# Projecting dt and three tiles pair by pair as chunks of w_ada land, and sending the gate's chunks through the weight slots

## The chip, the cores and the metric

One Trainium2 chip, eight cores, one program. The sequence of 2048 rows is cut in windows: core c computes the last 256 rows of its own window (the first 256 (c + 1) rows, with zeros ahead of them), and nothing is exchanged. The time is that of the slowest core, in microseconds on the device, as the median over several executions. TensorE is called PE, VectorE DVE, ScalarE ACT, GpSimd POOL, and SyncE, which issues most transfers, SP.

## The reference

One layer. c gives, through one matrix w_ada, a shift, a scale and a gate, each of 1024 numbers. The layer norm of x is scaled and shifted to h, h is projected, and two branches (attention, and a scan over state) are merged, projected and added to x with the gate.

```python
shift, scale, gate = jnp.split(jax.nn.silu(c) @ w_ada + b_ada, 3, axis=-1)
h = standardize(x) * (1.0 + scale[:, None, :]) + shift[:, None, :]
q, k, v, g_attn, z, xbc, dt_raw, g_merge = split_columns(h @ w_in, IN_WIDTHS)
...
xbc = jax.nn.silu(causal_depthwise_conv(xbc, conv_w, conv_b))
dt = jax.nn.softplus(dt_raw.astype(jnp.float32) + dt_bias.astype(jnp.float32))
...
res = DEEPNORM_ALPHA * x + gate[:, None, :] * out
return standardize(res) * ln_g + ln_b
```

## The kernel before

**Blocks and tiles.** The 2048 rows of a core go in four blocks of 512. In a block the kernel makes h transposed (8 row groups k of 128 channels by 512 tokens, split in a high and a low part for an exact product), then tiles of the projection xbc: four groups g of tiles t = 0, 2, 3, 4, 5 (t = 1 in the last block only). TILES lists them in order; TILES[0] to TILES[4] are group 0 of block 0. A tile is 8 x 3 matmuls (`three`, lines 632 to 636: high x high, high x low, low x high) of 128 x 512. After block 3 come attention, branches and output. dt, a narrow projection of 32 heads (64 columns with both parts), goes first: `project_dt`, line 666, 16 matmuls.

**What follows a tile.** ACT: `conv_in` (line 1092: first tap into a conv slot, and three columns of history), later `conv_tanh` (1117). DVE: `conv_taps` (1458: three taps), `conv_gate` (1505). PE: `turn` (682: four transposes into the one bank bank_x, once the tile is gated and the bank emptied), DVE: `take` (1512: empties the bank). PE turns tile n - 2 behind tile n (`turning`, 199). Three slots hold the conv output: `conv_in` of a tile waits until the tile three slots earlier is turned (1099 to 1102). Four PSUM banks (ubank) take the products in turn; one is free again when its tile is gated.

**dt.** ACT copies half of the product (`move_dt`), DVE adds (`join_dt`), ACT does `softplus` (1029: four functions and two table loads), DVE `decay_parts` and `cumulate`, ACT `decay_weights`, DVE `dt_weights`, PE `turn_dt` (706), DVE `take_dt`. In block 0 softplus stands ahead of the loop over tiles on ACT, decay_parts and cumulate on DVE too, and turn_dt behind TILES[2] (`TAKE_DT[0] = 2`).

**Weights.** LOADS orders all weight tiles (512 KB each; dt's 128 KB). SP loads tile l in slot l % 5 once the slot's last tile is used up (`load`, 507), so about five tiles ahead. ACT copies the high part three loads ahead of its use (`next_split`, `split`, 951), POOL subtracts the low part. In block 0 both parts are also stored to memory and read back by the other blocks as 2 x 512 KB; from TILES[18] on other weights are split and stored on the way (`pre_load`, `pre_store`).

**The start.** x of block 0 (2 MB, one transfer) lands, DVE takes statistics and scales it, PE transposes it. w_ada is laid out as six chunks of 2 MB, 512 columns by 8 rows k of 128. Chunks 0, 2, 1, 3 hold shift and scale, 4 and 5 the gate. The product with silu(c) is no matmul: every row is multiplied by its silu (DVE a chain of four or five rows in place, ACT three or four rows with `ada_scaled`, added up by POOL with `ada_add`), all is added to one row, and PE sums over the partitions with `ada_sums` (607: four matmuls of one column). After chunks 0 and 2 `ada_half` gives shift and scale for k = 0 to 3, after 1 and 3 for k = 4 to 7. ACT applies them (`h_full`, 975), DVE copies the high part (`h_high`), POOL or DVE subtracts the low part. The gate's two chunks are loaded by SP behind load 3, over memory of block 1's h, multiplied by ACT in tiles 1 to 5 (`GATE_ROWS`), summed by POOL in tiles 2 to 7 (`GATE_SUMS`), and by PE at tile 9.

## Time and profile before

| | us |
|---|---|
| median of three executions | 939.94 (937.55 to 992.17) |
| the profiled execution | 940.87 |
| its span on the slowest core, core 4 | 939.1 |
| spans of the other seven cores | 929.1 to 938.8 |
| PE busy on core 4 | 874.3 |
| DVE, ACT, POOL busy | 614.3, 390.5, 376.2 |

The span runs from the first to the last instruction of a core; the time of an execution has 1.8 us more around the longest of them. A timeline row gives start, duration, engine, line of the kernel, operation, the tile written <- the tiles read, the shapes, a count of merged instructions, and in brackets how long the engine was idle before and what ended that. Matmuls are pipelined: the rows of neighbours overlap, and the distance between starts is what one costs. A matmul of two float32 operands that are not split stands as two records. "PEclk" is the clock granted to PE as a share of 2.4 GHz.

### The profile page before, as it was taken

What the parts mean: (1) busy time and instruction counts of PE and PEld (TensorE: products, weight loads), DVE (VectorE), ACT (ScalarE), POOL (GpSimd) and SP (SyncE); (2) the same over time, 40 slices, a digit from 0 to 9 for tenths busy, and PEclk for the clock granted to TensorE, in tenths of its full rate; (3) what the DMA queues carried; (4) which work ended last, traced back from release to release, by engine and by line L of the source; (5) the groups of instructions that cost most, each with busy time, mean ns of one, the idle gap of its engine ahead of it and who ended that gap; (6) DMA issues with size and microseconds to landing.
All of it is one profiled execution on the core that took longest, in us unless ns stands there. A gap on an engine that the chain in (4) does not pass through costs nothing.

```text
span 939.1 us, 13346 instructions; the slowest of 8 cores (929.1 to 939.1 us)
## 1 busy us (share of the span) xinstructions
PE 874.3 (93%) x4888; PEld 738.8 (79%) x4888; DVE 614.3 (65%) x1164; ACT 390.5 (42%) x711; POOL 376.2 (40%) x211
## 2 busy tenths in 40 slices
PE   0378999999999999999999999999999999899995
PEld 0357877877877877877877898888888799899995
DVE  4876785558766768776666733774775764745744
ACT  2446744443433442433442443433524523535551
POOL 1653775412224412223310573361561551534672
PEclk9678999999999999999999999999999999999998
DMA  9889966599986798886745456365464469486461
GB/s 263 270 259 329 287 216 230 158 281 319 304 262 228 246 296 310 304 287 222 233 148 181 136 177 227 115 188 191 134 206 155 146 204 313 146 265 214 130 224 45
DMA packets 63376, 207.63 MB, mean 221 GB/s; under 512 B 6192, under 2 KB 15696, under 8 KB 61776
## 3 DMA queue, kind: packets, MB, share of 16 engines
q1 hardware_dynamic: 54944, 202.56, 66.4%
q10 hardware_dynamic: 8368, 4.23, 1.7%
q8 instruction: 39, 0.64, 0.3%
q14 instruction: 25, 0.20, 0.1%
HBM read 165.83 MB, written 40.93 MB: 220 GB/s over the span
## 4 chain that ended last, share of the span: by engine, by line
PE 82%; DVE 8%; DMA 5%; ACT 2%; issue 2%; POOL 1%; SPq 1%; DVEq 0%; ACTq 0%
PE ubank L634 21%; PE ubank L636 20%; PE ubank L635 20%; PE bank_o L703 5%; DMA w_raw<-w_tiles 4%; PE bank_x L689 3%; PE ubank L735 2%; PE ubank L733 2%; PE ubank L734 2%; PE bank_y L801 1%; DVE th L1346 1%; DMA xn<-x 1%; PE bank_y L604 1%; DVE conv L1474 1%; PE bank_o L796 1%
## 5 line engine op out<-in xcount | busy, mean ns | idle before, releaser
L634 PE MATMUL ubank<-h_hi,w_hi 128*128 128x512 f32 (+3 forms) x944 | 347.1, 368 | 1.8 <-DVE conv L1509 1.5
L636 PE MATMUL ubank<-h_hi,w_lo 128*128 128x512 f32 (+3 forms) x944 | 336.9, 357 | 0.0
L635 PE MATMUL ubank<-h_lo,w_hi 128*128 128x512 f32 (+3 forms) x944 | 336.1, 356 | 0.0
L1908 POOL TENSOR_TENSOR w_lo<-w_raw,w_hi 128x1024 fp32r<-128x1024 f32 x88 | 210.6, 2404 | 262.3 <-ACT w_hi L960 262.2
L634 PEld LDWEIGHTS ubank<-h_hi,w_hi 128*128 128x128 f32 x944 | 178.7, 189 | 28.6 <-issue 3.1
L635 PEld LDWEIGHTS ubank<-h_lo,w_hi 128*128 128x128 f32 x944 | 178.9, 189 | 25.9 <-issue 2.6
L636 PEld LDWEIGHTS ubank<-h_hi,w_lo 128*128 128x128 f32 x944 | 178.5, 189 | 26.2
L1474 DVE SCALAR_TENSOR_TENSOR conv<-ubank,prm,conv 128x509 f32<-128x509 f32 (+2 forms) x192 | 143.7, 749 | 38.2 <-ACT hist L1115 31.9
L1110 ACT ACTIVATE conv<-ubank,prm 128x512 f32<-128x512 f32 x64 | 49.8, 778 | 206.3 <-PE ubank L636 206.3
L1918 POOL TENSOR_TENSOR pre_lo<-pre_raw,pre_hi 128x1024 fp32r<-128x1024 f32 x18 | 43.3, 2407 | 148.6 <-ACT pre_hi L969 148.6
L960 ACT ACTIVATE w_hi<-w_raw 128x1024 fp32r<-128x1024 f32 x88 | 92.1, 1054 | 25.1 <-DMA w_raw<-w_tiles 16.1
L1469 DVE TENSOR_TENSOR conv<-conv,edge 128x3 f32<-128x3 f32 x48 | 10.6, 222 | 92.3 <-ACT conv L1110 71.6
L1923 POOL TENSOR_TENSOR h_lo<-hf,h_hi 128x512 fp32r<-128x512 f32 x28 | 37.8, 1349 | 60.8 <-DVE h_hi L1329 60.8
L634 PE MATMUL ubank<-ys_hi,w_hi 128*128 128x256 f32 x192 | 58.2, 303 | 0.5 <-DVE ys_lo L1783 0.5
L636 PE MATMUL ubank<-ys_hi,w_lo 128*128 128x256 f32 x192 | 54.2, 282 | 0.0
L635 PE MATMUL ubank<-ys_lo,w_hi 128*128 128x256 f32 x192 | 54.2, 282 | 0.0
L703 PE MATMUL bank_o<-xw,btok 128*128 128x512 f32 x112 | 50.7, 592 | 0.0
L1121 ACT ACTIVATE ubank<-conv 128x512 f32<-128x512 f32 x64 | 38.5, 602 | 23.3 <-DVE conv L1474 23.2
L1474 DVE SCALAR_TENSOR_TENSOR bc<-ubank,prm,bc 128x509 f32<-128x509 f32 (+3 forms) x60 | 41.7, 695 | 9.7 <-ACT hist L1115 7.7
L1509 DVE SCALAR_TENSOR_TENSOR conv<-ubank,conv 128x512 f32<-128x512 f32 x64 | 43.6, 681 | 2.0 <-ACT ubank L1121 2.0
L1540 DVE TENSOR_TENSOR xw<-bank_x,tokw 128x512 f32<-128x512 f32 (+1 forms) x64 | 39.4, 615 | 7.9 <-PE bank_x L689 7.9
L689 PE MATMUL bank_x<-ident,conv 128*128 128x128 f32 x256 | 38.3, 272 | 0.3 <-DVE xw L1540 0.3
(239 smaller groups left out, 1317.1 us busy)
## 6 DMA issues: line engine op xcount, KB each, us to landing
w_raw<-w_tiles SPq DMA_DIRECT2D x88, 512.0 KB, 3.9
w_hi<-w_parts SPq DMA_DIRECT2D x78, 512.0 KB, 5.9
w_lo<-w_parts SPq DMA_DIRECT2D x78, 512.0 KB, 7.1
ada_w<-w_ada SPq DMA_DIRECT2D x12, 1024.0 KB, 17.4
w_parts<-w_hi SPq DMA_DIRECT2D x20, 512.0 KB, 4.0
w_parts<-w_lo SPq DMA_DIRECT2D x20, 512.0 KB, 5.5
pre_raw<-w_tiles SPq DMA_DIRECT2D x18, 512.0 KB, 5.3
w_parts<-pre_hi SPq DMA_DIRECT2D x18, 512.0 KB, 8.5
```

Source lines behind the costliest of these rows:

```text
L634: pe.matmul(out_ap, a_hi, m_hi, start=first, stop=False)
L635: pe.matmul(out_ap, a_hi, m_lo, start=False, stop=False)
L636: return pe.matmul(out_ap, a_lo, m_hi, start=False, stop=last)
L689: mm = pe.transpose(bank_x[:, P * c:P * c + P], src[:, P * c:P * c + P], ident[:, :])
L703: mm = pe.matmul(bank_o[:, :], btok[:, pair, c, :], xw[:, c, :], start=(c == 0), stop=(c == n - 1))
L960: act.activation(w_hi[:, l % SLOTS, 0:n], w_raw[:, l % SLOTS, 0:n], ACT.Copy).then_inc(*hi_ready.done())
L1110: act.activation(conv_slot(key)[:, lo:T], bank[:, lo:T], ACT.Identity, scale=par("conv_w", 4 * ct + 3), bias=par("conv_b", ct)).then_inc(* ...
L1474: ins = dve.scalar_tensor_tensor(out[:, at:T], bank[:, at + w - 3:T + w - 3], par("conv_w", 4 * ct + w), out[:, at:T], ALU.mult, ALU.add)
L1509: dve.scalar_tensor_tensor(part, ubank[UNIT[key] % UBANKS][:, lo:T], 1.0, part, ALU.add, ALU.mult).then_inc(*gated.done())
L1540: ins = dve.tensor_tensor(view(xw[:, 0:n, ch]), src[:, 0:n], wide(tokw[:, b % 2, 0:n, pair], n), ALU.mult)
L1908: pool.tensor_tensor(w_lo[:, l % SLOTS, 0:n], w_raw[:, l % SLOTS, 0:n], w_hi[:, l % SLOTS, 0:n].bitcast(F32), ALU.subtract).then_inc(*lo_r ...
L1918: pool.tensor_tensor(pre_lo[:, s, :], pre_raw[:, s, :], pre_hi[:, s, :].bitcast(F32), ALU.subtract).then_inc(*prelo_ready.done())
```

## The change

w_ada's columns are laid out anew: chunk i = 0 to 3 holds 256 columns of shift and the same 256 of scale, so each gives two rows k of h (a pair). The rest:

- x of block 0 comes in four transfers of 128 rows, each with its own semaphore; DVE scales two of them and ACT two (with a bias nmr = -mean / std).
- Each chunk comes in four transfers, and between the chunks come loads 1, 2, 3, so that dt's weights and those of TILES[0] to [2] land along with them. DVE chains six of the eight rows in a PSUM bank, PE takes the other two as matmuls of one column (`ada_rows`), then `ada_sums`; `ada_pair` adds both and the bias.
- ACT copies h's high part too, POOL subtracts the low part for k = 0 to 5, DVE for 6 and 7.
- PE projects what a pair allows: dt, TILES[0] and TILES[1] pair by pair, TILES[2] rows 0 to 5 and then 6 and 7. Turning of TILES[1] and TILES[2] both stand behind TILES[4], and so does turn_dt (`TAKE_DT[0] = 4`); TILES[0] is still turned at n = 2.
- ACT does softplus(0) after conv_in(TILES[1]); DVE decay_parts and cumulate around the gate of TILES[0].
- The gate's 4 MB are eight loads of two rows each in the ring of weight slots, one behind each tile t = 3 of blocks 1 and 2; ACT multiplies them in place, POOL adds them up, PE sums them behind tile 1 of the last block.
- SP loads x of block 1 behind load 5, when all of block 0's x is transposed.

```diff
-GATE_ROWS = {1: range(0, 2), 2: range(2, 5), 3: range(5, 8), 4: range(8, 12), 5: range(12, 16)}
-GATE_SUMS = {2: range(0, 2), 3: range(2, 5), 4: range(5, 7), 5: range(7, 9), 6: range(9, 11), 7: range(11, 14)}
-TAKE_DT = [2] + [1] * (NB - 2) + [0]
+GATE_LOAD = {("x", 1 + i // GROUPS, i % GROUPS, 3): i for i in range(KT)}
+STAGED = 3
+TAKE_DT = [STAGED + 1] + [1] * (NB - 2) + [0]
...
+            if key in GATE_LOAD:
+                loads.append(("ga", GATE_LOAD[key]))
...
+ADA_PE = (0, 4)
+ADA_DVE = (1, 2, 3, 5, 6, 7)
 def turning(n):
-    key = due(n, 3 if TILES[n][1] == LAST and TILES[n][3] == 3 else 2)
-    if key and (key[3] == 1 or key[1] == LAST and TILES[n][3] == 2):
-        return None
-    return key
+    if n == STAGED:
+        return []
+    keys = [due(m, 3 if TILES[m][1] == LAST and TILES[m][3] == 3 else 2) for m in ((n - 1, n) if n == STAGED + 1 else (n,))]
+    return [key for key in keys if key and key[3] != 1 and not (key[1] == LAST and TILES[n][3] == 2)]
...
-                sp.dma_start(xn[:, :, :], x[T * b:T * b + T, :].rearrange("(t p) d -> p t d", p=P)
-                             ).then_inc(*x_landed.done())
+                for tt in range(NT):
+                    row = T * b + P * tt
+                    sp.dma_start(xn[:, tt, :], x[row:row + P, :]).then_inc(*x_landed[tt].done())
             def load_ada(n):
-                for half in range(2):
-                    rows = slice(KT // 2 * half, KT // 2 * (half + 1))
+                parts = len(ada_landed[n])
+                for part in range(parts):
+                    rows = slice(KT // parts * part, KT // parts * (part + 1))
                     sp.dma_start(ada_w[n][:, rows, :], w_ada[n].rearrange("p (k n) -> p k n", n=T)[:, rows, :]
-                                 ).then_inc(ada_landed[n][half], 16)
+                                 ).then_inc(ada_landed[n][part], 16)
...
-            for n in ADA_ORDER[0:3]:
+            load_ada(0)
+            load(0)
+            for n in range(1, STAGED + 1):
+                load(n)
                 load_ada(n)
-            load(0)
-            load_ada(ADA_ORDER[3])
-            for l in range(1, NL):
+            for l in range(STAGED + 1, NL):
                 store(l - STORE_LAG)
                 load(l)
-                if l == 3:
-                    sp.wait_ge(ada_sum, 3)
-                    sp.wait_ge(ada_summed, 3)
-                    for n in ADA_ORDER[4:6]:
-                        load_ada(n)
+                if l == STAGED + 2:
+                    sp.wait_ge(*ht_filled.at(KT))
+                    load_x(1)
+                if l == STAGED + 3:
                     sp.dma_start(maskb[:, :], kmask).then_inc(mask_landed, 16)
...
+            def ada_rows(i):
+                for k in ADA_PE:
+                    pe.wait_ge(ada_landed[i][k // 2], 16)
+                pe.wait_ge(*ada_taken.at(i))
+                for t in range(4):
+                    for k in ADA_PE:
+                        pe.matmul(bank_o[:, 8 * i + t:8 * i + t + 1], ada_w[i][:, k, P * t:P * t + P],
+                                  silu_c[:, k:k + 1], start=(k == ADA_PE[0]), stop=(k == ADA_PE[-1]))
...
             def ada_turn(i):
-                n = ADA_ORDER[i]
+                ada_rows(i)
                 pe.wait_ge(ada_sum, i + 1)
-                ada_sums(ubank[3 - n % 2], 4 * n, th[:, i % 2, :])
-            pe.wait_ge(const_landed, 48)
-            pe.wait_ge(*xn_ready.at(NT))
-            for k in range(4):
-                turn_h(0, k, sbank[k])
-            for i in range(3):
-                ada_turn(i)
-            for k in range(4, KT):
-                pe.wait_ge(*hf_ready.at(2 * (k - 3)))
-                turn_h(0, k, sbank[k % 4])
-            ada_turn(3)
+                ada_sums(bank_o, 8 * i + 4, th[:, i % 2, :])
+            def first_turn(k):
+                if k >= 3:
+                    pe.wait_ge(*hf_ready.at(2 * (k - 2)))
+                turn_h(0, k, sbank[k % 3])
...
+            pair = lambda i: range(2 * i, 2 * i + 2)
+            pe.wait_ge(const_landed, 48)
+            pe.wait_ge(setup_dve, 1)
+            pe.wait_ge(*xact_ready.at(1))
+            pe.wait_ge(*xn_ready.at(NT))
+            for k in range(3):
+                first_turn(k)
+            ada_turn(0)
+            first_turn(3)
+            first_turn(4)
+            project_dt(0, pair(0))
+            project(TILES[0], 0, 0, pair(0))
+            ada_turn(1)
+            project(TILES[1], 0, 0, pair(0))
+            first_turn(5)
+            first_turn(6)
+            project_dt(0, pair(1))
+            for tile in TILES[0:2]:
+                project(tile, 0, 0, pair(1))
+            ada_turn(2)
+            first_turn(7)
+            project_dt(0, pair(2))
+            for tile in TILES[0:2]:
+                project(tile, 0, 0, pair(2))
+            ada_turn(3)
+            project(TILES[2], 0, 0, range(6))
+            project_dt(0, pair(3))
+            for tile in TILES[0:3]:
+                project(tile, 0, 0, pair(3))
             for b in range(NB):
                 for p, key in enumerate(block_tiles(b)):
                     n = TILE[key]
                     g, t = key[2:]
-                    project(key, b, OWN0 - 4 if t == 1 else 0)
-                    if turning(n):
-                        turn(turning(n))
+                    if n >= STAGED:
+                        project(key, b, OWN0 - 4 if t == 1 else 0)
+                    if b == 0 and p == TAKE_DT[b]:
+                        turn_dt(b)
+                    for tile in turning(n):
+                        turn(tile)
                     if due(n, 3) and due(n, 3)[3] == 5:
                         accumulate(*due(n, 3)[1:3])
-                    if p == TAKE_DT[b]:
+                    if b and p == TAKE_DT[b]:
                         turn_dt(b)
-                    if b == 0 and p == 9:
-                        pe.wait_ge(*tok_ready.at(1))
+                    if b == LAST and p == 1:
+                        pe.wait_ge(*tok_ready.at(NB))
                         for a in (4, 5):
                             pe.wait_ge(*gate_summed.at((KT - 1) * (a - 3)))
-                            ada_sums(bank_s, S_ADA + 4 * (a - 4), gate_part[:, a - 4, :])
+                            ada_sums(bank_s, S_ADA + 4 * (a - 4), gate_part[a - 4][:, :])
...
+                if LOADS[l][0] == "ga":
+                    i = LOADS[l][1]
+                    act.wait_ge(*w_landed[l % SLOTS].at(LANDED[l]))
+                    for r in range(2):
+                        row = w_raw[:, l % SLOTS, T * r:T * r + T]
+                        k = 2 * (i % 4) + r
+                        act.activation(row, row, ACT.Copy, scale=silu_c[:, k:k + 1]).then_inc(*scaled_ready.done())
+                    return
...
+            act.wait_ge(*xbias_ready.at(1))
+            for tt in (2, 3):
+                ins = act.activation(xn[:, tt, :], xn[:, tt, :], ACT.Identity, scale=rstd[:, 0, tt:tt + 1],
+                                     bias=nmr[:, tt:tt + 1])
+            ins.then_inc(*xact_ready.done())
...
+            for i in range(4):
+                act.wait_ge(*adam_ready.at(i + 1))
+                for k in (2 * i, 2 * i + 1):
+                    h_full(0, k, sbank[k % 3])
+                    act.wait_ge(*hf_ready.at(2 * k + 2))
+                    act.activation(h_hi[0][:, k, :], hf[:, k % 2, :], ACT.Copy).then_inc(*hhi_ready.done())
+                if i < 2:
+                    split(2 + i)
...
-            softplus(0)
             for b in range(NB):
                 for p, key in enumerate(block_tiles(b)):
                     n = TILE[key]
                     if former and gate_first(n):
                         conv_tanh(TILES[n - 1])
...
+                    if n == 1:
+                        softplus(0)
                     if former and not gate_first(n):
                         conv_tanh(TILES[n - 1])
...
+                dve.wait_ge(ada_summed, i + 1)
+                dve.tensor_tensor(cols(ada[:, 0:16]), sums[:, 0], cols(par("b_ada", 0, 16)), ALU.add
                                   ).then_inc(setup_dve2, 1)
-                dve.wait_ge(setup_dve2, 5 + half)
+                dve.wait_ge(setup_dve2, 5 + i)
+                dve.tensor_tensor(cols(ada[:, 0:16]), sums[:, 1], cols(ada[:, 0:16]), ALU.add
+                                  ).then_inc(*ada_taken.done())
...
+            dve.wait_ge(*x_chain.at(9))
+            dve.scalar_tensor_tensor(nmr[:, :], mv[:, 0, :, 0], -1.0, rstd[:, 0, :], ALU.mult, ALU.mult
+                                     ).then_inc(*xbias_ready.done())
+            for tt in range(2):
                 x_scale(0, tt)
+            for tt in range(2, NT):
+                dve.sem_inc(*xn_ready.done())
+            dve.wait_ge(setup_dve2, 4)
...
+            for i in range(1, 4):
+                ada_chunk(i, 0, 1)
+                ada_pair(i - 1)
+                ada_chunk(i, 1)
+            ada_pair(3)
...
-            decay_parts(0)
-            cumulate(0)
             for b in range(NB):
                 for p, key in enumerate(block_tiles(b)):
                     n = TILE[key]
                     g, t = key[2:]
                     former = n and not (b == LAST and g and t == 0)
-                    if former and (n == 1 or gate_first(n)):
+                    if former and gate_first(n):
                         conv_gate(TILES[n - 1])
                     if b and t == 0:
                         edges(b, g)
                     conv_taps(key)
-                    if former and not (n == 1 or gate_first(n)):
+                    if n == 1:
+                        decay_parts(0)
+                    if former and not gate_first(n):
                         conv_gate(TILES[n - 1])
-                    if turning(n):
-                        take(turning(n))
+                    if n == 1:
+                        cumulate(0)
+                    if b == 0 and p == 2:
+                        dt_weights(0)
+                    if b == 0 and p == TAKE_DT[b]:
+                        take_dt(b)
+                    for tile in turning(n):
+                        take(tile)
                     if due(n, 3) and due(n, 3)[3] == 5:
                         add_state(*due(n, 3)[1:3])
-                    if b == 0 and p == 0:
-                        dt_weights(0)
-                    if p == TAKE_DT[b]:
+                    if b and p == TAKE_DT[b]:
                         take_dt(b)
-                    if b == 0 and p == 10:
+                    if b == LAST and p == 2:
...
+            def gate_rows(i, rows):
+                scaled = 2 * i
+                partial = gate_part[i // 4][:, :]
+                pool.wait_ge(*scaled_ready.at(scaled + 2))
+                if i % 4 == 0:
+                    pool.tensor_tensor(partial, rows[:, 0:T], rows[:, T:2 * T], ALU.add).then_inc(*gate_summed.done())
...
```

## Rows read from the trace of the kernel before

**Rows 1.** The page of the slowest core: its header, and section 1 (busy time and share).
```profile
span 939.1 us, 13346 instructions; the slowest of 8 cores (929.1 to 939.1 us)
...
PE 874.3 (93%) x4888; PEld 738.8 (79%) x4888; DVE 614.3 (65%) x1164; ACT 390.5 (42%) x711; POOL 376.2 (40%) x211
```

**Rows 2.** The list of waits, PE alone: us in total, times, longest.
```profile
PE bank_x L604 <- DVE xn L1318: 23.8, 1, 23.8
PE ubank L610 <- DVE th L1354: 21.2, 4, 6.5
PE bank_x L689 <- DVE bc L1509: 3.0, 1, 3.0
...
PE bank_y L904 <- DVE pbuf L1776: 1.2, 1, 1.2
```

**Rows 3.** Timeline of PE: start us, us, operation, count.
```profile
65.54 0.40 PE L676 MATMUL ubank<-h_lo,w_hi 128*64 128x512 f32 x1
...
95.55 0.60 PE L689 MATMUL bank_x<-ident,conv 128*128 128x128 f32 x4
...
101.48 0.60 PE L689 MATMUL bank_x<-ident,conv 128*128 128x128 f32 x4
```

**Rows 4.** Timeline of DVE and of PE where the long wait ends.
```profile
84.56 0.69 DVE L1509 SCALAR_TENSOR_TENSOR bc<-ubank,bc 128x512 f32<-128x512 f32 x1 [0.37 <-ACT ubank L1121]
...
85.31 1.11 PE L689 MATMUL bank_x<-ident,bc 128*128 128x128 f32 x4 [3.02 <-DVE bc L1509]
```

**Rows 5.** Windows of the span: length, busy us (count) of PE, PEld, DVE, ACT, POOL, clock, DMA.
```profile
82.00:84.00 2.00, 0.28 (x2) 0.00 (x0) 0.64 (x2) 2.00 (x8) 1.11 (x1) 1.00 1.07 260
...
85.00:91.00 6.00, 5.69 (x20) 4.82 (x21) 5.78 (x10) 5.71 (x10) 3.88 (x2) 0.50 1.02 325
```

**Rows 6.** Timeline of PE: transposes of x and column sums.
```profile
26.41 0.71 PE L604 MATMUL bank_o<-ident,xn 128*128 128x128 f32 x4
...
57.11 1.87 PE L610 MATMUL ubank<-ones,th 128*128 128x1 f32 x8 [6.08 <-DVE th L1354]
...
135.62 1.84 PE L610 MATMUL bank_s<-ones,gate_part 128*128 128x1 f32 x16
```

**Rows 7.** Timeline of DVE at the start.
```profile
12.74 4.85 DVE L1305 BATCH_NORM_STATS2 stats<-xn 128x6 f32<-128x512 f32 x8 [7.88 <-DMA xn<-x]
...
18.80 4.88 DVE L1318 TENSOR_SCALAR xn<-xn,mv,rstd 128x1024 f32<-128x1024 f32 x4
```

**Rows 8.** Timeline of ACT, 20 to 75 us and one table load later.
```profile
20.66 0.72 ACT L993 ACTIVATE ada_w<-ada_w,silu_c 128x512 f32<-128x512 f32 x1 [0.27 <-DMA ada_w<-w_ada]
...
33.27 0.72 ACT L993 ACTIVATE ada_w<-ada_w,silu_c 128x512 f32<-128x512 f32 x1 [1.12 <-DMA ada_w<-w_ada]
...
59.54 1.02 ACT L983 ACTIVATE hf<-bank_x,adam 128x256 f32<-128x256 f32 x2 [11.76 <-DVE adam L1366]
...
63.91 1.05 ACT L960 ACTIVATE w_hi<-w_raw 128x1024 fp32r<-128x1024 f32 x1
...
68.18 0.72 ACT L1032 ACTIVATE dtmp<-dtmp,prm 32x512 f32<-32x512 f32 x1 [0.67 <-DVE dtmp L1409]
...
72.91 0.72 ACT L1038 ACTIVATE dtmp<-dtmp,ones 32x512 f32<-32x512 f32 x1
...
73.66 0.78 ACT L1110 ACTIVATE bc<-ubank,prm 128x512 f32<-128x512 f32 x1
...
120.32 1.28 ACT L1121 ACT_TABLE_LOAD   x1
```

**Rows 9.** Timeline of DVE, the three taps of one tile.
```profile
96.70 2.32 DVE L1474 SCALAR_TENSOR_TENSOR conv<-ubank,prm,conv 128x509 f32<-128x509 f32 x3 [4.14 <-ACT hist L1115]
```

**Rows 10.** Section 5 of the page: the POOL part of splitting h.
```profile
L1923 POOL TENSOR_TENSOR h_lo<-hf,h_hi 128x512 fp32r<-128x512 f32 x28 | 37.8, 1349 | 60.8 <-DVE h_hi L1329 60.8
```

**Rows 11.** Tile w_lo, 195 to 345 us (last line of it), and a window of blocks 0 and 1.
```profile
DMA to landing us min/median/max: 6.0/7.9/15.8
...
180.00:260.00 80.00, 80.00 (x364) 62.68 (x363) 58.11 (x110) 32.65 (x57) 19.12 (x9) 1.00 0.93 290
```

197 lines of the change are left out of this document (85 added, 112 removed).

## Prediction

> **What bounds the kernel now.** I read the page first, its header and the busy shares, then PE's list of waits, then the timeline of each engine to 140 us. TensorE (PE) is busy 93% of the span [rows 1], and the list of waits says where the rest goes: 23.8 us before the first transposes, 21.2 us in four waits for the sums of w_ada, and one wait of 3.0 us for the gate of the first tile [rows 2]. The longest one after it is 1.2 us [rows 2]. So the last 837 of 939 us are PE at work without a hole, and a change of the prologue is worth what it moves one instant: the start of the tile from which PE never waits again, TILES[5]. Its first matmul follows the transposes at 101.48 by 0.36, so it starts at 101.84 [rows 3]; the last dt matmul ends at 65.54 + 0.40 = 65.94, which I call T [rows 3]. TILES[5] starts T + 35.9. Everything below asks for T and for this distance in the new kernel.
>
> In these 35.9 us PE does three tiles of 24 matmuls (5.93 - 0.44 = 5.5 us each, between the transposes at 95.55 and 101.48 [rows 3]), waits 3.0, and does two more. The wait ends at 85.31, when the first tile's gate is done [rows 4].
>
> **Clock.** PE's last matmul before that wait ends at 82.3; the granted clock is 1.00 in 82 to 84 and 0.50 (1.2 GHz) from 85 to 91 although PE works from 85.31 [rows 5]. So a full stop of 3.0 us cost about 6 us at half speed, 3 us of work. Half speed also rules the prologue: eight passes of a column sum take 1.87 us there and 16 passes 1.84 us at 2.4 GHz [rows 6]; three transposed rows of h take 2.6 (23.82 to 26.41 [rows 2, 6]).
>
> **Step 1, x (gain).** Now: x lands at 12.74, eight statistics take 4.85, four scalings on VectorE (DVE) 4.88, PE starts at 23.82 [rows 2, 7]. New: x in four pieces, so three quarters of the statistics run while the rest lands; 12.7 + two statistics 1.2 + moments, root, reciprocal 1.2 (17.6 to 18.8 now) + nmr 0.2 = 15.3. ScalarE (ACT) scales two rows by something like L960, 1.05 each [rows 8]: 17.45. DVE's two are hidden beside them. PE starts 6.4 us earlier.
>
> **Step 2, four chunks and their chain.** w_ada lands at 6.3 us per chunk (33.27 - 20.66 over two [rows 8]); a chunk and its weight tile are 2.5 MB, 7.9 us. First chunk 20.6; last one 33.3 + 6.3 + 1.7 MB of weight tiles at the same rate 5.3 = 45. DVE's own chain (six products, 0.77 each with an operand in PSUM, as 2.32 for three [rows 9]) needs 4.6 us per chunk, so it is no bound, and would not be one at twice that, since PE asks for the sums of chunks 2 and 3 later still.
> What binds is a round trip, once per pair. From the end of a column sum: DVE's two additions and adam 0.75 (0.56 now, from 57.11 + 1.87 to 59.54 [rows 6, 8], plus one small addition); ACT hf 1.05, its copy to h_hi 0.6 (half of an L960), the next hf 1.05, copy 0.6; GpSimd's (POOL's) h_lo 1.45 from there (1.35 on the mean [rows 10], here beside DVE); dt's last row 0.46; then twelve matmuls of two tiles 2.75, the new ada_rows (8 matmuls, 16 passes) 1.7 to 1.9, ada_sums 0.9. Sum, with the hand-overs, 11.5 us at 2.4 GHz. At 1.2 GHz the PE part doubles until the clock returns after about 6 us [rows 5]: 14.6 us. Both are longer than the 7.9 us of the data. ada_rows is 32 matmuls, 64 passes, that the kernel had not before (3.7 us a chunk at half speed): it replaces fifteen ACT products and eleven POOL sums that lay beside other work, but here it stands on the chain.
> First sum ends at 17.45 + three rows 2.6 + ada_rows 3.7 + 1.87 (each slow) = 25.3 with a little of it at full clock. The first round has one tile only and no second: 10.3 (13.4 slow). Then two rounds, then the end: 0.75 + two hf and copies 3.3 + h_lo of row 7 on DVE 0.8 + 0.4 = 5.3; TILES[2]'s 18 matmuls (4.1) hide in it.
> T = 25.3 + 10.3 + 2 x 11.5 + 5.3 = 63.9 if the clock stays up; 25.3 + 13.4 + 2 x 14.6 + 5.3 = 73.2 if it falls in every round. Now T is 65.9. By then three tiles are three quarters done, 12.3 us of matmuls more than now.
>
> **Step 3, what happens to these 12.3 us (given back).** PE finishes dt and the three tiles at T + 4.1 and its next instruction in order is the transpose of TILES[0], which waits for that tile's gate. ACT gets there in this order: conv_in(0) 0.85 from T + 1.4, split(4) 1.05, conv_in(1) 0.85, the whole softplus 5.45 (68.18 to 73.63), a table load 1.28 and tanh 0.6 (both as at 120.32) [rows 8], DVE's gate 0.75 [rows 4]: T + 12.3. PE stands still for 8.2 us. Cumulate, decay parts and dt_weights of DVE, which stand behind in its queue, are done before PE's turn_dt, now at tile 4.
> PE goes on cold for 6 us [rows 5]: transposes 1.04 [rows 4], TILES[3] ends at T + 21.15, TILES[4] at T + 26.6, turn_dt and the transposes of TILES[1] at T + 28.45. Now a second wait, which is new. Turning TILES[2] needs bank_x emptied, take(TILES[1]); DVE has before it, in order, conv_taps(TILES[4]). Its first tap by ACT writes the conv slot of TILES[1] (three slots) and so waits for the transposes just done. 28.45 + ACT 0.9 + taps 2.3 + gate 0.6 + take_dt 0.3 + take 0.7 = T + 33.3 [rows 8, 9]. A stop of 5.0 us, and 6 us at half speed again: 2.3 us lost. TILES[5] starts T + 34.35 and with the loss is worth T + 36.7: 0.8 later against T than now.
>
> **Step 4, the gate's 4 MB.** In block 0 they go, and with them the late weight tile that held ACT on the slow cores; the order of ACT's work in step 3 takes its place. The 16 ACT products, 15 POOL sums (0.7 and 1.3 us each) lie under PE in blocks 1 and 2, where ACT is busy 32.65 and POOL 19.12 of 80 us [rows 11]. Column sums move from tile 9 to the last block, 1.84 either way; take_dt of the last block comes about when that tile ends: 0 to 0.3. Each chunk takes one of five slots, so the four loads behind it go out three tiles ahead of use, not four: 17.8 us. The slowest landing of block 1 was 15.8 [rows 11], plus 1.6 for the chunk itself: 17.4. Hidden, narrowly, with DMA at 0.93. On the SP queue a chunk waits for its slot and nothing behind it waits longer. Price nothing; if uncovered, 1 to 3 us per chunk. SP also asks for block 1's x later, behind load(5), which waits for dt at T: 2.6 MB at the chunks' rate land by T + 10, before DVE's statistics behind TILES[1]'s gate at about T + 18; load(5) itself lands first and is split after softplus in any case.
>
> **Sum.** -2.0 (T) + 0.8 = -1.2: span 937.9. The profiled execution took 940.87 with a span of 939.1, 1.8 around it, and lay 0.9 above the median of 939.94. On the scale of the medians: 939.94 - 1.2 = 938.7, say 939.
>
> **Rivals.**
> B. The clock falls in every round. For it: in the first 5.5 us of a round PE works in pieces, 1.3 us in all, and no row shows the clock through such a stretch. Against: none of its full stops there is over 1.9 us, and the one before the fall in the rows was 3.0. T = 73.2, time 939.9 + 7.3 + 0.8 = 948.0. The Trainium skill (TensorE: Matmul & The Clock Gate, HAM oscillation) says that bursts of matmuls parted by waits can start slow every time, the clock falling in each wait; by that rule it is this rival. The trace agrees for the stop of 3.0 us and shows none shorter.
> C. The ring of weights starves in blocks 1 and 2: the side of slower. Place: the four tiles behind each of eight chunks. It decides from a landing over 17.8 us. At 2.6 us a chunk it is 21 us: 960. Against it: median landing 7.9 [rows 11]. A light form, 1 to 8 us, is likelier: 940 to 947.
> D. The chain of a round is short enough for the data to bind: last quarter 45, T = 45 + 1.5 + 0.9 + 5.3 = 52.7 and time 939.9 - 13.2 + 0.8 = 927.5. Against: the steps of a round would have to shrink by 3.6 us.
> The cores span 929.1 to 939.1 [rows 1]. The rows are those of the slowest, with its 3.0 us wait and the slow clock after it; the shorter ones have less of both to win and may get slower, without a change of the time, which is that of the slowest core.
>
> **Chances.** Forecast 0.45 (931 to 944 by itself: steps 1 to 3 are off by up to 2 us each); B, in whole or for one or two rounds, 0.32; C light 0.11, heavy 0.04; D 0.05; rest 0.03. The range that leaves out D's far end and heavy C is 931 to 950. Two per cent is 18.8 us, about what a measurement of this kernel tells from no change: faster 0.03, same 0.92, slower 0.05.
>
> **What would show it.** PE's first transposes at about 17.5 (step 1). Column sums ending near 25, 36, 47, 59 (forecast) or 25, 39, 53, 68 (B), with the clock in between. The two stops of PE, 8 us for the gate of TILES[0] and 5 us for take(TILES[1]), on its list of waits; if either is missing the time is lower by it. All eight cores' spans close together. PE without waits from 190 to 480; a wait for w_hi or w_lo there is C. The forecast is wrong most likely through T.

## The result and the profile after

The changed kernel takes 955.47 us (median of four, 954.27 to 957.45) against 939.13 for the kernel before: ratio 1.0182, 95% interval 1.0155 to 1.0209. It is slower by 1.8%, about 17 us; the interval does not tell whether by more than 2%. The time lies above the forecast range of 931 to 950. An execution can fall in a slower state, in which some cores show a lower clock (992.17 us, one of the four of the kernel before), and ratios are of the others alone. In the profiled execution the eight cores span 944.7 to 953.4 us.

The page of the slowest core, core 1, as in [rows 1]:

```profile
span 953.4 us, 13500 instructions; the slowest of 8 cores (944.7 to 953.4 us)
...
PE 890.3 (93%) x4952; PEld 750.9 (79%) x4952; DVE 605.7 (64%) x1166; ACT 389.5 (41%) x706; POOL 360.1 (38%) x202
```

PE's list of waits, for [rows 2]:

```profile
PE bank_x L629 <- ACT xn L1074: 17.3, 1, 17.3
PE bank_x L722 <- DVE xw L1615: 9.0, 4, 5.8
PE bank_x L722 <- DVE bc L1583: 7.9, 1, 7.9
PE ubank L707 <- POOL h_lo L2017: 5.8, 4, 3.5
...
PE bank_x L722 <- DVE btok L1598: 1.3, 1, 1.3
```

The wait at the start went from 23.8 to 17.3 us and the four for column sums are gone. Both stops that the forecast named are there (7.9 and, within the 9.0, 5.8). New and not forecast are 3.5 us for h_lo, 1.3 for btok and the rest of the xw line. They lie at 335, 388 and 415 us, where the kernel before has none.

To find the loss, the same instants are set side by side: the last dt matmul of block 0 starts, dt's first matmul of blocks 1 and 3, the first matmul of a branch on ys_hi, the last transposes. PE's timeline, core 1 after:

```profile
71.09 0.39 PE L708 MATMUL ubank<-h_lo,w_hi 128*64 128x512 f32 x1
...
187.13 0.48 PE L707 MATMUL ubank<-h_hi,w_hi 128*64 128x512 f32 x1
...
479.52 0.48 PE L707 MATMUL ubank<-h_hi,w_hi 128*64 128x512 f32 x1
...
635.85 0.68 PE L665 MATMUL ubank<-ys_hi,w_hi 128*128 128x256 f32 x1
...
942.45 0.44 PE L994 MATMUL bank_y<-ident,og 128*128 128x128 f32 x2 [0.35 <-ACT og L1352]
```

and core 4 before:

```profile
185.17 0.48 PE L675 MATMUL ubank<-h_hi,w_hi 128*64 128x512 f32 x1
...
466.56 0.48 PE L675 MATMUL ubank<-h_hi,w_hi 128*64 128x512 f32 x1
...
619.50 0.68 PE L634 MATMUL ubank<-ys_hi,w_hi 128*128 128x256 f32 x1
...
928.15 0.44 PE L927 MATMUL bank_y<-ident,og 128*128 128x128 f32 x2 [0.35 <-ACT og L1274]
```

One core can mislead, so these instants were read on all eight cores of each profiled run. Each entry is a mean over the cores, with the smallest and largest where they matter; "blocks" is from dt of block 1 to dt of block 3:

| us | before | after | difference |
|---|---|---|---|
| last dt matmul starts | 64.9 (64.0 to 65.6) | 68.5 (64.8 to 71.1) | +3.6 |
| from there to dt of block 1 | 116.9 (113.5 to 120.4) | 116.5 (115.7 to 117.6) | -0.4 |
| blocks | 281.6 (281.4 to 283.2) | 290.7 (288.9 to 293.4) | +9.1 |
| to the first branch | 153.4 | 155.5 | +2.2 |
| to the last transposes | 306.7 | 306.5 | -0.2 |

The sum is 14.2, and the slowest cores' spans differ by 14.3. The gate's column sums (1.8 us) moved from the second row to the fourth; without them these rows are +1.5 and +0.4. So 9 of the 14 us went in blocks 1 and 2, on every core, where the forecast put nothing.

**How those 9 us come about.** SP's timeline after, ahead of PE's longest new stop:

```profile
315.74 0.33 SPq L548 DMA_DIRECT2D w_raw<-w_ada  x1
322.07 0.32 SPq L542 DMA_DIRECT2D w_hi<-w_parts  x1
322.43 0.44 SPq L542 DMA_DIRECT2D w_lo<-w_parts  x1
323.22 0.33 SPq L558 DMA_DIRECT2D pre_raw<-w_tiles  x1
```

The same place before, 2.7 us earlier by dt's start (325.9 against 328.6):

```profile
313.00 0.32 SPq L524 DMA_DIRECT2D w_hi<-w_parts  x1
313.36 0.43 SPq L524 DMA_DIRECT2D w_lo<-w_parts  x1
317.44 0.33 SPq L534 DMA_DIRECT2D pre_raw<-w_tiles  x1
```

The gate's load stands where the weight tile was, the weight tile one tile later (322.07), and pre_raw behind it at 323.22, 5.4 us ahead of dt's first matmul instead of 8.4. The timeline of the other engines tells what hangs on it:

```profile
330.42 1.06 ACT L1045 ACTIVATE pre_hi<-pre_raw 128x1024 fp32r<-128x1024 f32 x1 [6.98 <-DMA pre_raw<-w_tiles]
331.39 1.01 ACT L1059 ACTIVATE hf<-bank_y,adam 128x256 f32<-128x256 f32 x2
...
334.27 1.27 POOL L2017 TENSOR_TENSOR h_lo<-hf,h_hi 128x512 fp32r<-128x512 f32 x1 [0.36 <-DVE h_hi L1404]
...
335.59 0.64 PE L707 MATMUL ubank<-h_hi,w_hi 128*64 128x512 f32 x1 [3.52 <-POOL h_lo L2017]
```

ACT waits 7.0 us for a weight tile that nobody needs before attention. Behind it in ACT's order stands the last row of block 2's h, behind that h_lo, and PE needs it now. The matmul after the stop takes 0.64 and not 0.48 as at 187.13 and 479.52, so half speed comes on top of the 3.5 us. All eight cores have this stop, of 1.7 to 3.8 us. In the chain that ended last the same resource shows from its other side:

```profile
323.22 7.18 DMA pre_raw<-w_tiles
...
360.55 15.68 DMA w_parts<-pre_lo
378.04 9.64 DMA w_parts<-pre_lo
```

pre_raw has two slots. A load waits for the store of the slot's last tile, and SP issued the next load at 376.24, one hundredth after a store of 15.68 us had landed. Load, split, store and load again is a loop with little slack. ACT's waits for pre_raw in blocks 1 and 2, in the view of that tile, before and after:

```profile
  DMA pre_raw<-w_tiles: 10.5, 4
```

```profile
  DMA pre_raw<-w_tiles: 35.6, 10
```

ACT also waits for the gate's own loads there, 7.0 us in two waits on this core, which is not pre_raw's doing.

### The profile page after: what moved, and what is told of

Read it like the earlier page. It is cut to its first block, busy times and chain, and to the rows that moved or that the text cites. A ratio compares the mean times of both kernels' runs of the same rounds, so it can differ in the third digit from the quotient of the medians.

```text
span 953.4 us, 13500 instructions; the slowest of 8 cores (944.7 to 953.4 us)
## 1 busy us (share of the span) xinstructions
PE 890.3 (93%) x4952; PEld 750.9 (79%) x4952; DVE 605.7 (64%) x1166; ACT 389.5 (41%) x706; POOL 360.1 (38%) x202
## 4 chain that ended last, share of the span: by engine, by line
PE 75%; DMA 10%; DVE 7%; ACT 3%; SPq 2%; issue 2%; POOL 1%; DVEq 0%; ACTq 0%; POOLq 0%
PE ubank L665 18%; PE ubank L667 18%; PE ubank L666 18%; PE bank_o L736 5%; DMA w_parts<-pre_lo 4%; DMA w_raw<-w_tiles 3%; PE bank_x L722 3%; DMA pre_raw<-w_tiles 2%; DMA ada_w<-w_ada 2%; PE ubank L766 2%; PE ubank L768 2%; DVE conv L1548 2%; PE ubank L767 2%; PE bank_y L836 1%; PE bank_y L629 1%
## 5 line engine op out<-in xcount | busy, mean ns | idle before, releaser
L665 PE MATMUL ubank<-h_hi,w_hi 128*128 128x512 f32 (+3 forms) x944 | 351.3, 372 | 1.8 <-DVE conv L1583 1.5
L666 PE MATMUL ubank<-h_lo,w_hi 128*128 128x512 f32 (+3 forms) x944 | 339.8, 360 | 0.0
L665 PEld LDWEIGHTS ubank<-h_hi,w_hi 128*128 128x128 f32 x944 | 181.7, 193 | 29.7 <-issue 3.7
L666 PEld LDWEIGHTS ubank<-h_lo,w_hi 128*128 128x128 f32 x944 | 181.6, 192 | 26.6 <-issue 2.6
L667 PEld LDWEIGHTS ubank<-h_hi,w_lo 128*128 128x128 f32 x944 | 181.1, 192 | 26.9
L1543 DVE TENSOR_TENSOR conv<-conv,edge 128x3 f32<-128x3 f32 x48 | 13.5, 280 | 89.5 <-ACT conv L1187 73.6
L2017 POOL TENSOR_TENSOR h_lo<-hf,h_hi 128x512 fp32r<-128x512 f32 x30 | 38.5, 1282 | 51.8 <-DVE h_hi L1404 36.6
L1548 DVE SCALAR_TENSOR_TENSOR bc<-ubank,prm,bc 128x509 f32<-128x509 f32 (+3 forms) x60 | 41.7, 695 | 14.6 <-ACT hist L1192 11.2
L1198 ACT ACTIVATE ubank<-conv 128x512 f32<-128x512 f32 x64 | 38.6, 603 | 23.8 <-DVE conv L1548 23.7
```

What stands on the lines that cost most here:

```text
L665: pe.matmul(out_ap, a_hi, m_hi, start=first, stop=False)
L666: pe.matmul(out_ap, a_hi, m_lo, start=False, stop=False)
L667: return pe.matmul(out_ap, a_lo, m_hi, start=False, stop=last)
L1548: ins = dve.scalar_tensor_tensor(out[:, at:T], bank[:, at + w - 3:T + w - 3], par("conv_w", 4 * ct + w), out[:, at:T], ALU.mult, ALU.add)
```

## The experiments

All ratios are to the kernel before, run on the same chip in the same rounds (its medians were 939.1 to 941.4). The columns are those of the table above, means of eight cores in one profiled execution each, T for the start of the last dt matmul, and T to block 1 for the stretch behind it.

| kernel | ratio (95%) | T | T to block 1 | blocks |
|---|---|---|---|---|
| before | 1 | 64.9 | 116.9 | 281.6 |
| after | 1.0182 (1.0155 to 1.0209) | 68.5 | 116.5 | 290.7 |
| e1_no_gate | 1.0089 (1.0060 to 1.0118) | 66.9 | 117.3 | 281.4 |
| e2_gate_b0 | none, see there | 67.7 | 116.8 | 291.6 |
| e3_late_pre | 1.0364 (1.0341 to 1.0386) | 64.4 | 117.0 | 316.1 |
| e4_no_rows | 1.0096 (1.0078 to 1.0114) | 61.1 | 116.8 | 290.6 |
| e5_own_buffer | 1.0113 (1.0031 to 1.0194) | 68.2 | 117.8 | 286.5 |
| e6_own_norows | 1.0049 (1.0011 to 1.0086) | 61.2 | 117.0 | 287.7 |
| e7_softplus | 1.0150 (1.0045 to 1.0255) | 68.0 | 115.9 | 291.6 |
| e8_filled | 1.0166 (1.0084 to 1.0247) | 67.2 | 117.3 | 292.3 |
| e9_gate_early | 1.0086 (1.0066 to 1.0107) | 67.7 | 118.8 | 283.2 |
| e10_early_norows | 1.0057 (1.0024 to 1.0091) | 61.6 | 119.8 | 285.1 |
| e11_all | 0.9992 (0.9958 to 1.0027) | 61.6 | 115.7 | 281.8 |
| e12_loads_only | 1.0088 (1.0059 to 1.0118) | 68.6 | 116.6 | 283.3 |
| e13_all_softplus | 1.0041 (1.0015 to 1.0067) | 61.8 | 117.5 | 284.4 |
| e14_rows_later | 1.0039 (1.0011 to 1.0068) | 61.8 | 118.0 | 282.2 |

**The gate in blocks 1 and 2: e1, e2, e3.**

```diff
-GATE_LOAD = {("x", 1 + i // GROUPS, i % GROUPS, 3): i for i in range(KT)}
+GATE_LOAD = {}                                                # e1
+GATE_LOAD = {block_tiles(0)[4 + 2 * i]: i for i in range(KT)} # e2
...
-                    if TILE[key] - 4 in PRE_AT:               # e3, on the kernel before
-                        pre_load(PRE_AT[TILE[key] - 4])
+                    if TILE[key] - 5 in PRE_AT:
+                        pre_load(PRE_AT[TILE[key] - 5])
```

> The changed kernel without the gate's product: its eight loads, its sixteen ACT products and its POOL sums are gone (two fills with zeros stand for the sums, the column sums stay), so the gate is its bias alone. Theory 1, the queue: against the kernel before, the changed one loses 11.0 us between its dt matmuls of block 1 (187 us) and the start of the last block (511 us), because each gate load pushes the four weight loads behind it, and with them the transfer of pre_raw behind those in SP's queue, one tile later; ACT then waits for pre_raw (7.0 us at 330.4) with the rows of h behind it. Without the loads all of that goes: 955.5 - 11 = 944 to 945, no PE wait over 0.6 us between 110 and 500 us. Theory 2, the clock and the start alone: what is lost there comes from where PE stands relative to the clock and from DVE's order after the later start; then the time stays at 953 to 955.

All eight cores have 281.4 us in the blocks: the loss is gone to the tenth. PE's list of waits from 110 to 500 us is one line on the slowest core:

```profile
PE bank_x L722 <- DVE xw L1615: 0.3, 1, 0.3
```

The gate's way is the cause of the 9 us. The ratio of 1.0089 (some 948) is above the 944 to 945 expected: against the kernel before, T is 2.0 us later on the mean, the way to the first branch 1.4 longer, with the column sums, and the end 1.6 (308.3 for 306.7). The five times lie between 944.3 and 951.2.

> The kernel before, with nothing changed but that SP issues each pre_raw transfer one tile later (behind the load of the next tile). No gate load, no change at the start. Theory 1, the queue: this is the push by itself, on all eighteen transfers where the changed kernel has it on about sixteen; ACT waits 3 to 7 us for pre_raw at most of them and PE stops where rows of h or a gate stand behind: 945 to 955 against 939.1. Rival, the 4 MB and their work are what costs: the transfer has slack, 939 to 940.

The kernel before, with only this push, gets 34 us slower, and 945 to 955 was expected. Its slowest core, the same list from 110 to 500 us:

```profile
PE bank_x L689 <- DVE xw L1540: 11.9, 3, 8.6
PE bank_y L604 <- ACT hf L983: 9.4, 2, 5.6
PE ubank L675 <- POOL h_lo L1923: 2.9, 1, 2.9
```

The waits for xw and h_lo are those of the changed kernel, larger, and one for hf is new, without a byte or an instruction added. A late pre_raw alone makes a loss of this kind; how much of the changed kernel's 9 us it makes, this run does not tell.

> The changed kernel with the same eight gate loads in the same ring, but behind tiles 4, 6, ... 18 of block 0, where no pre_raw transfers are yet issued but for the first. Volume, ACT products and POOL sums are the same. Theory 1, the queue: the cost hangs on pre_raw standing behind the pushed loads, so blocks 1 and 2 lose nothing and the time is that of the kernel without the gate, 944 to 947. Rival, the work itself: 4 MB more and sixteen products cost the same wherever they stand; 953 to 956, or more since block 0 also stores its split weights.

Four times lay from 952.98 to 975.09, too far apart for a ratio, and the blocks take 291.6: a miss for the theory as I had put it. In block 1, where no gate load is left, PE stops 5.6 us at 227 on core 3 and ACT waits 6.7 us for the first pre_raw, which SP issued at 205.05, against 194.94 on the same core without the gate. The push at block 0's end reaches the first pre_raw, and the two-slot loop carries it on. That last step is read from the trace, not tested.

**Slot, work or transfers: e5, e12.** e5 keeps the gate's loads at their place in SP's queue and the work on them, but in two free rows of their own. SP waits until the rows are free again, and on no core did that hold it. e12 is e5 without the ACT and POOL work.

```diff
-                    sp.dma_start(w_raw[:, l % SLOTS, :], w_ada[4 + i // 4][:, 2 * T * (i % 4):2 * T * (i % 4) + 2 * T]
-                                 ).then_inc(*w_landed[l % SLOTS].done())
+                    for r in range(2):
+                        at = 2 * T * (i % 4) + T * r
+                        sp.dma_start(gate_w[r][:, :], w_ada[4 + i // 4][:, at:at + T]).then_inc(*ga_landed.done())
```

> The changed kernel with the gate's eight loads issued at the same places of SP's queue, the same 4 MB, the same ACT products and POOL sums two tiles ahead of where the load stands, but into two rows of their own that are free in blocks 1 and 2, not into a weight slot. The ring keeps five tiles. Theory 1, the slot: what costs is that the four loads behind a gate load, and the transfers to and from pre_raw behind them, are issued a tile late. Then PE has no wait over 0.6 us between 110 and 500 us, the stretch from the dt matmuls of block 1 to turn_dt of the last block is 313.4 us as without the gate (324.5 in the changed kernel), and the time is 944 to 950, that of the kernel without the gate. Rival, the work: 4 MB of transfers and sixteen products cost by themselves, the stretch stays near 324 us and the time at 954 to 957.

> The kernel with rows of their own for the gate's loads in blocks 1 and 2, without the ACT products and POOL sums on them (the gate is its bias alone); the 4 MB still move at the same places of SP's queue. That kernel with the work lost 3 to 10 us in blocks 1 and 2 (284 to 291 us against 281.4). If the transfers are what costs there, 284 to 291 stay; if it is ACT's sixteen products with their waits, the two blocks take 281.4 on every core.

Neither expectation holds alone. Going down the table, the blocks take 290.7, 286.5 without the slot, 283.3 without the work too, 281.4 without the transfers too: about 4.2, 3.2 and 1.9 us. The ranges over cores overlap (283.4 to 290.9 and 282.0 to 286.3), and kernels that treat the gate alike differ by 1 to 2 us too (286.5 and 287.7 in e5 and e6, 290.6 to 292.3 in four with the gate in the ring), so the first share is surer than the split of the other two, which stays open.

**The start: e4, e8, e7.**

```diff
-ADA_PE = (0, 4)
-ADA_DVE = (1, 2, 3, 5, 6, 7)
+ADA_DVE = tuple(range(KT))            # e4: no ada_rows
...
+            filler(8)                 # e8: zeros times ident into ubank[0], 23 in all
             first_turn(7)
...
-                    if n == 1:        # e7, ACT; DVE's gate goes ahead of decay_parts too
-                        softplus(0)
                     if former and not gate_first(n):
                         conv_tanh(TILES[n - 1])
+                    if n == 1:
+                        softplus(0)
```

> The changed kernel with all eight rows of a chunk in DVE's chain and none as PE matmuls (ada_rows, 1.7 to 3.4 us of PE in each of the four rounds, is gone; DVE has two products of 0.7 us more). Theory: PE's part stands on the chain of every round, so the last dt matmul, now at 71.5, comes at 63 to 67 and the time falls by about as much, to 948 to 951. Rival: DVE's chain or the landing of the chunks bounds a round once it is shorter; then PE waits for the sums and the last dt matmul stays at 69 to 72.

T falls by 7.4 to 61.1, and 7.1 of it reach block 1. PE waits for DVE's chain ahead of the first column sum alone, 2.8 to 4.0 us on the eight cores, so the chain bounds that sum and none of the later ones.

> The changed kernel with 23 small matmuls more: zeros times the identity, 128 columns, added to the open sums of dt, placed in the gaps of 0.3 to 1.8 us between 38 and 55 us where PE waits for rows of h. They change no result. Theory, the clock: in the changed kernel the granted clock falls to 0.50 at 42 to 45, 50 to 59 and 63 to 69 us behind such gaps. Filled, the clock stays at 1.00 through 38 to 70, the last dt matmul comes at 65 to 67 and not 71.5, and the time falls by 3 to 5 us, to 950 to 953. Rival: the rounds are set by ACT, DVE and POOL whatever the clock; the last dt matmul stays at 70 to 72.

T lies within 65.9 to 68.4 where the changed kernel has 64.8 to 71.1: the mean is 1.3 lower. But six other kernels with this start and no filling (e1, e2, e5, e7, e9, e12) have means of 66.9 to 68.6, so no gain is shown; only the latest core is earlier than in any of them (69.1 to 72.8). The clock still fell, behind work. PE of e8's core 4, busy without a gap (columns as in [rows 5], PE alone):

```profile
32.00:36.00 4.00, 4.00 (x30) 0.94 1.02 316
36.00:40.00 4.00, 4.00 (x12) 0.50 1.01 350
```

and its timeline there:

```profile
33.05 0.39 PE L672 MATMUL ubank<-h_hi,w_lo 128*128 128x512 f32 x1
33.27 1.84 PE L646 MATMUL bank_o<-silu_c,ada_w 128*128 128x1 f32 x16
34.97 1.34 PE L635 MATMUL bank_o<-ones,th 128*128 128x1 f32 x8
36.18 0.77 PE L670 MATMUL ubank<-h_hi,w_hi 128*128 128x512 f32 x1
```

The stretch ahead of the fall is mostly the 24 passes of one column of `ada_rows` and the column sums. In the changed kernel too, the clock of every core falls one to three times between 34 and 63 us with PE busy without a stop just ahead, in such passes. e4 and e10, which have no `ada_rows`, have no fall of this kind on any core, only falls behind waits. Core 0 of the changed kernel, then of e4:

```profile
34.00:37.50 3.50, 3.50 (x27) 1.00 1.00 366
38.00:44.00 6.00, 5.45 (x16) 0.50 1.00 388
```

```profile
30.00:38.00 8.00, 6.92 (x32) 1.00 1.03 343
38.00:45.00 7.00, 4.87 (x26) 1.00 1.00 383
```

So `ada_rows` cost its own passes and the clock behind them, and the 7.4 us of e4 are both; how they share is not measured. e8's own time did not fall as expected; the blocks took 292.3.

> The changed kernel with one part undone in order only: ACT does the tanh of TILES[0] ahead of softplus, and DVE the gate of TILES[0] ahead of decay_parts. Theory: the 7.9 us stop of PE for that gate becomes 2.5 us; turn_dt behind TILES[4] and the tanh of TILES[1] then come 5 us too early for softplus and cost some of it back; TILES[5] starts 2 to 5 us earlier, 951 to 954. Rival: the end of this stretch is set by the weight tiles that land at 89.9 and later, behind block 1's x; then every gain there turns into a longer wait at TILES[3] or [4] and the time stays at 955 to 956.

The rival's time held, 1.0150 with a wide interval, but not through late weight tiles. On the slowest core the first stop shrank to 3.5 us; 2.8 us for turn_dt and 2.0 us more for take(TILES[1]) took its place:

```profile
PE bank_x L722 <- DVE xw L1615: 7.8, 1, 7.8
PE bank_x L722 <- DVE bc L1583: 3.5, 1, 3.5
...
PE bank_s L744 <- DVE diag L1522: 2.8, 1, 2.8
```

**Towards a version that keeps the gain: e6, e9, e10, e11.** e6 is e5 with e4. e9 takes the gate out of the ring and loads it as two chunks where the changed kernel's transfers stand still, from 50 to 72 us (the DMA share is 0.01 in its window from 50 to 59 us). e10 is e9 with e4. e11 adds two orders.

```diff
+                if l == STAGED + 1:              # e9
+                    for n in (4, 5):
+                        sp.wait_ge(ada_sum, n - 2)
+                        sp.wait_ge(ada_summed, n - 2)
+                        load_ada(n)
...
+                    if n == STAGED + 1:          # e11, DVE
+                        take_dt(b)
+                        take(turning(n)[0])
                     conv_taps(key)
...
-            project(TILES[2], 0, 0, range(6))    # e11, PE
+            project(TILES[2], 0, 0, range(4))
             project_dt(0, pair(3))
+            project(TILES[2], 0, 0, pair(2))
```

> The same as the kernel with rows of their own for the gate, and besides all eight rows of a chunk in DVE's chain, none as matmuls. If the two losses are independent, they add: the part without matmuls moved the dt matmuls of block 1 from 187.1 to 176.5 us, and of that 5.0 us were lost again in blocks 1 and 2. With the slot loss gone, 176.5 + 313.4 + the last block and the rest (441 us) gives 931 to 935, faster than the kernel before at 939.8. Rival: an earlier start meets the transfers at another phase and gives it back in block 0 or 1; 940 to 945.

> The changed kernel with the gate's 4 MB taken out of the ring of weight slots and loaded right behind load 4, into the memory of chunks 1 and 2, in the 50 to 72 us where no transfer ran in the changed kernel; ACT multiplies the sixteen rows in tiles 2 to 6 of block 0, POOL adds them in tiles 3 to 7. Theory: transfers and work are then covered, blocks 1 and 2 are those of the kernel without the gate (their dt matmuls 144.2 and 137.1 us apart on every core, 281.4 in all, where the changed kernel has 290 to 294), and the time is that of the kernel without the gate, 944 to 950. Rival: the sixteen products stand in ACT's queue in the tiles where it already comes late (softplus, splits waiting for weights that land at 90), so block 0 grows; 950 to 956 with dt of block 1 later than T + 118.

> The same, with all eight rows of a chunk in DVE's chain and none as matmuls. Sum from parts measured apart: the last dt matmul at 60 to 65, 117 us to the dt matmuls of block 1, 281.4 for blocks 1 and 2, 154.8 for the next stretch, 307 to the end: 920 to 925 where the kernel before has 928, so 932 to 938, at or just below the kernel before. Rival: an earlier start is given back in block 0, where splits wait for weights; 940 to 945.

> The same as that, and two orders changed at the start. DVE takes dt's columns and TILES[1] ahead of the taps of TILES[4], so the stop of PE for take(TILES[1]), 5.2 us on every core and a granted clock of 0.50 behind it, should shrink to 1 to 2 us. PE does dt's last rows ahead of rows 4 and 5 of TILES[2]. Together 3 to 6 us less than the kernel without these orders: 927 to 934. Rival: the stop moves on to the next tile, since the tanh of TILES[3] or a weight tile is late too; no more than 1 us less.

e9 halves the loss: 1.0086, as without any gate. From dt of block 1 to dt of block 2 every core takes 140.7 us as in the kernel before; block 2 still loses 1.8 on the mean. Its price is 2.3 us more from T to block 1, put down to the products in ACT's queue. e6 and e10 miss their sums: some 945 and 946 us where 931 to 935 and 932 to 938 were expected. T is where it was expected, 61, but the blocks take 281.4 on one core of e10 (core 6) and 290.1 on another (core 2) of the same run. ACT's waits for pre_raw on core 6 and on core 2:

```profile
  DMA pre_raw<-w_tiles: 5.7, 4
```

```profile
  DMA pre_raw<-w_tiles: 43.4, 12
```

So the loop is delayed on some cores with no gate in the ring at all (in the kernel before on core 2, 283.2); what starts it there was not found. e11 gains over e10 the 3 to 6 us expected of its orders, but on e10's time, so its 940 misses the 927 to 934: T to block 1 falls from 119.8 to 115.7, the blocks take 281.8, and PE's stop for take(TILES[1]) is 3.7 us or less:

```profile
92.89 1.09 PE L717 MATMUL bank_x<-ident,conv 128*128 128x128 f32 x4 [3.74 <-DVE xw L1610]
```

Its ratio is 0.9992 (0.9958 to 1.0027): no difference from the kernel before. It reaches dt of block 1 at 177.3 against 181.8 on the mean, but gives back 0.2 in the blocks, 1.9 up to the first branch (column sums, clock) and 1.4 up to the end (308.1 for 306.7), where its slowest core waits 1.8 us for mix_lo. Why an earlier start ends so was not tried.

> The kernel with the gate loaded early, no row as matmul, TILES[1] taken before the taps of TILES[4] and dt ahead of the end of TILES[2], and now also the tanh and the gate of TILES[0] ahead of softplus. Alone, that order shortened the stop for TILES[0] from 7.9 to 3.5 us and gave it back at turn_dt (2.8 us) and in a longer stop for take(TILES[1]) (7.8 us for 5.2), because the taps of TILES[4] stood ahead of that take. Here they don't. Theory: dt's matmuls of block 1 come 2 to 4 us earlier than at 175.9 to 179.0, and the ratio to the kernel before is 0.993 to 0.998. Rival: the stop only moves on again, ratio 0.998 to 1.002 as measured without that order (0.9992).

> The same, with the gate's sixteen ACT products in tiles 3 to 6 instead of 2 to 6. With the products in tiles 2 to 6 the dt matmuls of block 1 stood 119 to 121 us behind the last dt matmul of block 0, without them 116 to 117, so they cost about 3 us in ACT's queue. Theory: the part in tile 2 is what costs, 1 to 2 us come back, ratio 0.991 to 0.997. Rival: four products a tile further on delay the rows of x and conv_in there as much; no difference of more than 0.5 us to the other kernel.

Both theories missed. The order of softplus loses here too: 2.4 us at turn_dt and 5.1 at take(TILES[1]) on e13's slowest core, 1.0041 for 0.9992. Later products change nothing in the time (1.0039), which is e14's rival. e11 stays the best version, and none beats the kernel before by more than the measurement.

## Why the prediction was wrong

**Step 1 was right.** PE's first transposes start at 17.33 (forecast 17.45).

**Step 2 was wrong in size.** Column sums ended at 25.0, 36.6, 50.0 and 63.5 on core 1, and the last dt matmul at 71.5 where 63.9 was forecast. The first round took 11.6 (forecast 10.3 at full clock, 13.4 at half), the next two 13.4 and 13.5 (11.5 and 14.6). By its numbers this is rival B for most of the way, and it was a matter of core: core 5 ended at 65.2, near the forecast. The windows of core 1 (columns as in [rows 5]):

```profile
38.00:42.00 4.00, 1.94 (x11) 1.03 (x10) 3.49 (x5) 3.48 (x6) 2.60 (x3) 1.00 1.01 375
42.00:46.00 4.00, 4.00 (x11) 3.03 (x12) 0.28 (x1) 0.00 (x0) 2.28 (x1) 0.57 1.03 415
46.00:50.00 4.00, 4.00 (x29) 3.75 (x27) 0.00 (x0) 0.00 (x0) 0.00 (x0) 0.87 0.79 324
50.00:59.00 9.00, 5.81 (x15) 3.73 (x16) 4.26 (x9) 3.20 (x6) 2.54 (x2) 0.50 0.01 3
59.00:63.00 4.00, 4.00 (x30) 3.71 (x28) 0.00 (x0) 0.00 (x0) 0.00 (x0) 0.93 0.00 0
63.00:69.00 6.00, 6.00 (x16) 4.83 (x17) 2.11 (x7) 3.20 (x6) 0.00 (x0) 0.50 0.01 1
```

The argument against B was that no stop was over 1.9 us. The clock fell three times all the same: at 42 us, behind 4 us with PE busy for 1.9 in pieces and no stop over 0.92, and at 49 and 63 us at the end of ada_rows and column sums, with no stop at all. The term that was too small is thus `ada_rows`, put in a round at 1.7 to 1.9 us: e4, without it, brings T down by 7.4 and has no fall behind busy PE. The third fall also broke the claim that TILES[2]'s 18 matmuls hide in the last chain: at half speed they end at 70.4, so the end took 8.0 us and not 5.3. By the Trainium skill (TensorE: Matmul & The Clock Gate, HAM oscillation) it is waits between bursts that make the clock fall; the fall at 42 agrees, those behind busy one-column passes do not.

**Step 3 was right in mechanism, a little too dear.** The two stops were 7.9 and 5.8 us (8.2 and 5.0 forecast), at T + 11.9 and T + 32.5, and the half speed behind the first lasted some 3 us, not 6. e7 and e11 show that they are links of one chain: the order changed for the first was paid back at the second and at turn_dt, while the one changed for the second, together with dt's order, took 4.1 us off (T to block 1, e10 to e11). The prediction said that cores without the old 3.0 us stop might get slower; four had none (T to block 1 is 113.5 to 113.9 there), and now all eight have both stops.

**Step 4 was wrong, and it is the larger miss.** "On the SP queue a chunk waits for its slot and nothing behind it waits longer" was the sentence that failed. The weight tiles' lead was weighed (17.4 against 17.8 us, and PE waited for none over 0.3 us), but not what SP issues behind them. pre_load and pre_store are tied to the load of a tile, so a ring one slot shorter pushes them by the same tile, into a two-slot loop for which ACT had waited 10.5 us before already. ACT, whose share of 41% (32.65 of 80 us) was taken as cover, waits in order: 7 us there are 7 us for h. e1 prices the step at 9.3 us where it was priced at nothing, e3 shows the link by itself, and e5 and e12 put some 5 of the 9 us on the work and the transfers even without the slot. Rival C had the right place and nearly the light form's size (1 to 8 us), but named the wrong resource, w_hi and w_lo. The prediction took T for its likeliest fault; with this step at nothing the time would have stayed inside its range (e1: 948).

**The sum.** On the slowest cores, forecast -1.2, measured +14.3: T +5.6 for -2.0; from there to dt of block 1 -3.6, of which the column sums that moved out are 1.8, so -1.8 for +0.8; blocks 1 and 2 +11.0 for 0; the way to the first branch +3.4, of which the column sums are 1.8 and half speed in one small tile 1.5; the rest -2.0, since core 4 had been slower there before. That the second of these is below the forecast is partly luck of the core: 119.6 on core 4 before is 2.7 above the mean.

## What to carry to other kernels

Before something is put in a ring or a queue, list everything that is issued relative to that ring, not only what lies in it: side transfers tied to a load move with it. A low busy share of an in-order engine is no cover for a wait; ask what stands behind the waiting instruction, and whether a loop over few slots sets when the data can come at all. Price work on a chain by a run without it: `ada_rows` was put at 1.7 to 1.9 us a round, and leaving it out moved T by 7.4. And read the instants of all cores: a stop that only some cores have is a price that the others can still get.

## What the hardware showed that was not expected

The clock fell behind work and not only behind waits: behind `ada_rows` and column sums, as e8 and e4 show above. The last block has a place where the same work ends in either clock. There, on every core of both kernels, PE stops 0.25 to 0.27 us, does sixteen matmuls of 32 x 32 for dt in 1.97 us, and goes on with a small tile of 24 matmuls of 128 x 260. On six cores before and four after, and on all eight of e1, that tile ran at full clock; on the others it began at 1.2 GHz. PE of core 1 after:

```profile
500.00:512.00 12.00, 11.73 (x61) 1.00 0.54 189
512.00:517.00 5.00, 5.00 (x31) 0.66 0.42 170
```

It is worth 1.5 us: the stretch up to the first branch takes one of two values on every core, 154.8 or 156.3 with the column sums there, 153.0 or 154.5 before. What decides between them is not shown. The same program's T varied over cores by 7 us (65.6 to 72.8 in e5). And one store of 512 KB from pre_lo took 15.68 us from issue to landing, where the median of its kind was 9.6 and that of the loads to pre_raw 5.8.
